# Attention bodies that never open a category behind the end of another, levelled projection work, and more buffers at both ends

**Profiler page.** One profiled execution on the slowest core, in us unless ns is written; L12 is line 12 of the kernel. 1 busy time (PEld: TensorE's weight loads), 2 busy tenths in 40 slices (PEclk: granted clock), 3 DMA queues, 4 the chain that ended last, 5 costly groups with the idle time before them and its releaser, 6 DMA issues.

```text
span 4413.4 us, 65732 instructions; the slowest of 8 cores (4394.0 to 4413.4 us)
## 1 busy us (share of the span) xinstructions
PE 4119.8 (93%) x26074; PEld 2088.6 (47%) x26074; DVE 1415.1 (32%) x2375; ACT 1148.0 (26%) x1366; POOL 179.3 (4%) x343
## 2 busy tenths in 40 slices
PE   7798898888885899999999999999999999999998
PEld 4555555555553344444444444444444444444444
DVE  0133333334346351135121212265212612121227
ACT  0166666666644211103101010102110210101010
POOL 0000000000000000000000000000000000000000
PEclk9999999999996899999999999999999999999999
DMA  8505041402103354476444444666445844444441
GB/s 142 92 3 96 8 90 23 75 11 51 28 11 68 81 124 72 72 149 134 84 79 73 80 74 79 112 134 166 86 73 115 166 82 80 73 80 73 79 80 77
DMA packets 62949, 360.86 MB, mean 82 GB/s; under 512 B 6848, under 2 KB 11328, under 8 KB 28224
## 3 DMA queue, kind: packets, MB, share of 16 engines
q0 software_dynamic: 48816, 302.31, 39.1%
q1 hardware_dynamic: 13840, 54.35, 3.6%
HBM read 637.94 MB, written 20.97 MB: 149 GB/s over the span
## 4 chain that ended last, share of the span: by engine, by line
PE 86%; DVE 7%; issue 3%; DMA 2%; ACT 2%; DVEq 0%; POOL 0%; ACTq 0%; POOLq 0%
PE ps L596 37%; PE ps L608 27%; PE ps L521 7%; PE ps L480 6%; PE ps L502 5%; PE ps L477 4%; DVE sb_arena L1104 2%; DVE ps L1086 2%; DMA sb_arena<-xt 2%; ACT sb_arena L926 1%; DVE sb_arena L1098 0%; DVE sb_arena L1207 0%; DMA sb_arena<-w_dn 0%; ACT sb_arena L1008 0%; PE ps L537 0%
## 5 line engine op out<-in xcount | busy, mean ns | idle before, releaser
L596 PE MATMUL ps<-sb_arena 128*128 128x512 bf16 x7680 | 1669.5, 380 | 15.8 <-ACT sb_arena L1008 13.3
L608 PE MATMUL ps<-sb_arena 128*128 128x512 bf16 x5632 | 1220.5, 380 | 5.4 <-DMA sb_arena<-w_dn 5.4
L596 PEld LDWEIGHTS ps<-sb_arena 128*128 128x128 bf16 x7680 | 751.5, 98 | 920.8 <-issue 24.6
L608 PEld LDWEIGHTS ps<-sb_arena 128*128 128x128 bf16 x5632 | 551.5, 98 | 671.5 <-issue 9.1
L934 ACT ACTIVATE sb_arena<-ps,sb_arena 128x1024 bf16<-128x1024 f32 (+1 forms) x630 | 645.2, 1065 | 378.1 <-PE ps L502 376.3
L521 PE MATMUL ps<-sb_arena 128*128 128x129 bf16 x5774 | 461.1, 229 | 160.2 <-DVE sb_arena L1104 105.6
L1018 ACT ACTIVATE sb_arena<-ps 128x512 f32<-128x512 f32 x256 | 152.3, 596 | 1386.4 <-PE ps L596 1386.4
L521 PEld LDWEIGHTS ps<-sb_arena 128*128 128x128 bf16 x5774 | 363.1, 101 | 306.1 <-issue 281.4
L480 PE MATMUL ps<-sb_arena 128*128 128x512 bf16 (+1 forms) x1408 | 368.6, 397 | 59.4 <-DMA sb_arena<-xt 45.7
L1250 DVE TENSOR_TENSOR sb_arena<-sb_arena 128x512 bf16<-128x512 f32 x256 | 176.6, 692 | 690.4 <-ACT sb_arena L1018 690.4
L1262 DVE TENSOR_TENSOR sb_arena<-sb_arena,ps 128x512 f32<-128x512 f32 x192 | 131.8, 686 | 456.5 <-PE ps L608 456.5
(11 more groups left out here) (71 smaller groups left out, 1123.0 us busy)
## 6 DMA issues: line engine op xcount, KB each, us to landing
sb_arena<-w_up POOLq DMA_DIRECT2D x64, 1024.0 KB, 8.6
sb_arena<-w_dn POOLq DMA_DIRECT2D x64, 1024.0 KB, 8.6
sb_arena<-xt POOLq DMA_DIRECT2D x84, 512.0 KB, 9.8
sb_arena<-w_gate POOLq DMA_DIRECT2D x32, 1024.0 KB, 10.4
sb_arena<-w_o POOLq DMA_DIRECT2D x32, 1024.0 KB, 23.4
sb_arena<-w_br POOLq DMA_DIRECT2D x16, 1024.0 KB, 8.6
sb_arena<-x_own SPq DMA_DIRECT2D x4, 4096.0 KB, 38.3
out<-sb_arena SPq DMA_DIRECT2D x16, 1024.0 KB, 4.1
```

Of the source, the lines that this page charges most:

```text
L596: mm = h.matmul(out=bank[bk], lhsT=w[:, c, :], rhs=x[:, c, :], start=(c == 0), stop=(c == n_c - 1))
L608: mm = h.matmul(out=bank[banks[b]], lhsT=source(8 * k + c, b), rhs=wv[:, c, :], start=(k == 0 and c == 0), stop=(k == 1 and c == 7))
```

**Old kernel.**

| what | us |
|---|---|
| lowest of the three runs | 4412.48 |
| profiled execution, its time | 4414.98 |
| profiled execution, span of its slowest core | 4413.4 |
| TensorE busy in it | 4119.8 (93%) |
| VectorE busy | 1415.1 (32%) |
| ScalarE busy | 1148.0 (26%) |
| granted TensorE clock, mean | 0.973 |

**Task.**

```python
proj = x @ w_in                      # q, k, v | sgu u, v | gates
q, k, v = ...                        # 8 heads, two maps of 64, values of 128
s = einsum(q, k) * 64 ** -0.5 - slope[h] * abs(i - j)     # both maps
p = softmax(s);  w = p[map 0] - lam * p[map 1]
attn = rms_norm(w @ v) * gain * (1 - lambda_init)
sg = u * (W_s @ layer_norm(v_sg) + b_s)                   # chunks of 128, gelu ahead
merged = gate0 * (attn @ w_branch_attn) + gate1 * (sg @ w_branch_sg)
x = layer_norm(alpha * x + merged @ w_o)
x = layer_norm(alpha * x + square(relu(x @ w_up)) @ w_down)
```

**Modification.**

- A body takes no first product of a category if it already holds a product; it may now take up to four where a category's four waiting products are alike, else three or two. The choice of products moves to a function of its own.
- Projection work is dealt out so that each body's estimated TensorE time is level over a head, and it goes ahead of the products where these open a category.
- In a body with a diagonal and another score step, the diagonal scores are issued first on TensorE.
- 11 buffers of exponentials in place of 10; the square in the closing pieces goes to the accumulator's own place.
- The first 16 quarters of far x use 14 places (six old, eight new ones in memory used later).
- In the passes, six up slots in place of four are multiplied with the first half of the tokens ahead of the transposes of the second half, and the last down products go through the first two blocks of tokens by column tile.

```diff
-N_E = 10
+N_E = 11
...
+def products_by_body(steps, products, n_batches):
+
+    out, done = [], 0
+    while len(out) < n_batches or done < len(products):
+        n = len(out)
+        waiting = 0
+        while done + waiting < len(products) and products[done + waiting]["e"] < 2 * n:
+            waiting += 1
+        alike = sum(s["cat_no"] == products[done]["cat_no"] for s in products[done:done + waiting]) if waiting else 0
+        most = len(products) if n >= n_batches else 2 if waiting < 4 else 4 if alike == 4 else 3
+        body = []
+        while done < len(products) and len(body) < most and products[done]["e"] < 2 * n:
+            if body and products[done]["first"] and n < n_batches:
+                break
+            body.append(done)
+            done += 1
+        out.append(body)
+    return out
+
+
+def projection_shares(steps, products, groups, by_body, first_body):
+
+    width = lambda s: s["q"][1] - s["q"][0]
+    shares = [0.0] * len(by_body)
+    for pos in range(6):
+        window = range(first_body[pos], first_body[pos + 1])
+        total = sum(unit_time(g) * units(g) for g in groups[pos + 2])
+        other = {n: 0.2 + sum(0.054 * width(s) for s in steps[2 * n:2 * n + 2])
+                 + sum(0.114 * width(products[i]) for i in by_body[n]) for n in window}
+        low, high = 0.0, 20.0
+        for _ in range(60):
+            level = (low + high) / 2
+            if sum(max(0.0, level - other[n]) for n in window) < total:
+                low = level
+            else:
+                high = level
+        for n in window:
+            shares[n] = max(0.0, high - other[n])
+    return shares
...
-        most = 2
-        if n < n_batches:
-            waiting = sum(1 for s in products[done:] if s["e"] < 2 * n)
-            if waiting >= 6:
-                most = 3
-        else:
-            most = len(products)
-        while done < len(products) and len(body["products"]) < most and products[done]["e"] < 2 * n:
-            body["products"].append(products[done]["product"])
-            done += 1
-
-        if queue:
-            target = total * (n + 1 - window[0]) / (window[1] - window[0])
...
+        owed += shares[n]
+        if n + 1 in first_body[1:7]:
+            owed += 10.0
...
+        begins = bool(chosen) and products[chosen[0]]["first"]
+        left = sum(unit_time(g) for g, _ in queue if g is open_group)
+        if open_group is not None and left <= owed + 0.25:
+            give(body["before"], -1.0)
+            if ready and n >= ready[0][1]:
+                body["after"].append(("out", ready.pop(0)[0]))
             else:
-                if ready and n >= ready[0][1]:
-                    body["before"].append(("out", ready.pop(0)[0]))
-                give(body["after"], True)
+                give(body["after"], 0.1)
+        elif open_group is not None:
+            give(body["before"] if begins else body["after"], 0.1)
         elif ready and n >= ready[0][1] and n < n_batches:
             body["before"].append(("out", ready.pop(0)[0]))
+            give(body["after"], 0.1)
+        else:
+            give(body["before"] if begins else body["after"], 0.1)
...
+    def scored_in(body):
+
+        return sorted(body["scores"], key=lambda e: (steps[e]["cat"] != "diag", e))
...
+        far_first = far + [at(up0 + 4 * K * i, [4, 512], BF16) for i in range(8)] + far[:2]
+        far_of = lambda q: far_first[q] if q < 16 else far[q % 6]
...
-                    for e in body["scores"]:
+                    for e in scored_in(body):
                         scores(e)
...
-                        early = 4 if qd == 0 else 0
+                        early = 6 if qd == 0 else 0
...
-                            for b in range(8):
-                                for ct in range(4):
+                            for b, ct in [(b, ct) for ct in range(4) for b in range(2)] + [
+                                    (b, ct) for b in range(2, 8) for ct in range(4)]:
...
-                        h.tensor_tensor(out=tB, in0=tA, in1=tA, op=ALU.mult).then_inc(closing, 1)
+                        h.tensor_tensor(out=o[:, 0, :, 0:128], in0=tA, in1=tA, op=ALU.mult).then_inc(closing, 1)
```

More of the change, by code:

```diff
@@ L79, in attention_steps @@
         s["e"] = e
+        s["begun"] = False
     for i, s in enumerate(products):
@@ L125, in bodies_of @@
 def bodies_of(steps, products, cats, groups):
     n_batches = (len(steps) + 1) // 2
-    bodies, done, pieces, ready = [], 0, [], []
     first_body = [next(s["e"] for s in steps if s["pos"] == pos) // 2 for pos in range(8)] + [n_batches]
[L130 to L137, removed]
-                assert not queue and open_group is None
-                queue = [(g, u) for g in groups[pos + 2] for u in range(units(g))]
-                spent, total = 0.0, sum(unit_time(g) for g, _ in queue)
-                window = (first_body[pos], first_body[pos + 1])
-        most = 2
-        if n < n_batches:
-            waiting = sum(1 for s in products[done:] if s["e"] < 2 * n)
-            if waiting >= 6:
-                most = 3
-        else:
-            most = len(products)
-        while done < len(products) and len(body["products"]) < most and products[done]["e"] < 2 * n:
-            body["products"].append(products[done]["product"])
-            done += 1
-        if queue:
-            target = total * (n + 1 - window[0]) / (window[1] - window[0])
[L156 to L182, removed]
-                if ready and n >= ready[0][1]:
-                    body["after"].append(("out", ready.pop(0)[0]))
-                elif queue:
-                    give(body["after"], True)
-            elif left:
-                give(body["before"] if starts else body["after"], True)
-            else:
-                if ready and n >= ready[0][1]:
-                    body["before"].append(("out", ready.pop(0)[0]))
-                give(body["after"], True)
@@ new lines, in bodies_of, with give @@
+    by_body = products_by_body(steps, products, n_batches)
+    shares = projection_shares(steps, products, groups, by_body, first_body)
+    bodies, pieces, ready, summed = [], [], [], {}
+    queue, open_group, owed = [], None, 0.0
+    for n, chosen in enumerate(by_body):
+        body = dict(scores=[e for e in (2 * n, 2 * n + 1) if e < len(steps)], before=[], products=chosen, after=[],
+                    ahead=[], pieces=[], roots=[])
+        for pos in range(6):
+            if n == first_body[pos]:
+                assert not queue and open_group is None
+                queue, owed = [(g, u) for g in groups[pos + 2] for u in range(units(g))], 0.0
+        owed += shares[n]
+        if n + 1 in first_body[1:7]:
+            owed += 10.0
+        def give(where, limit):
+            nonlocal open_group, owed
+            while queue and owed > limit:
+                g, u = queue.pop(0)
+                if where and where[-1][0] is g:
+                    where[-1][2] = u + 1
+                else:
+                    where.append([g, u, u + 1])
+                owed -= unit_time(g)
+                open_group = g if u < units(g) - 1 else None
+                if open_group is None:
+                    return
+        begins = bool(chosen) and products[chosen[0]]["first"]
[4 more added lines that the diff above has]
+                body["after"].append(("out", ready.pop(0)[0]))
+            else:
+                give(body["after"], 0.1)
+        elif open_group is not None:
+            give(body["before"] if begins else body["after"], 0.1)
@@ L193, in bodies_of @@
         elif ready and n >= ready[0][1] and n < n_batches:
             body["before"].append(("out", ready.pop(0)[0]))
+            give(body["after"], 0.1)
+        else:
+            give(body["before"] if begins else body["after"], 0.1)
+        while n + 1 in first_body[1:7] and queue:
+            give(body["after"], -1.0)
         near = any(steps[e]["cat"] == "diag" for e in body["scores"])
-        ends = [products[i] for i in body["products"] if products[i]["last"]]
+        ends = [products[i] for i in chosen if products[i]["last"]]
@@ L214, in bodies_of @@
         bodies.append(body)
-        n += 1
     used = {f: i for i, body in enumerate(bodies) for f, k in body["ahead"] + body["pieces"] if k == 3}
@@ L274, in build_nc @@
     rooted_in = {f for body in bodies for f in body["roots"]}
+    def scored_in(body):
+        return sorted(body["scores"], key=lambda e: (steps[e]["cat"] != "diag", e))
+    score_no = {e: n + 1 for n, e in enumerate(e for body in bodies for e in scored_in(body))}
     with ExitStack() as es:
@@ L297, in build_nc @@
         far = [at(64 * K + 4 * K * i, [4, 512], BF16) for i in range(6)]
+        slot_at = [128 * K, 128 * K + 20608, 104 * K]
+        up0 = 128 * K + 41216
+        far_first = far + [at(up0 + 4 * K * i, [4, 512], BF16) for i in range(8)] + far[:2]
+        far_of = lambda q: far_first[q] if q < 16 else far[q % 6]
```

(56 more changed lines are left out.)

**Forecast.** TensorE was taken to set the end. Gains of 75 + 12 + 15 + 9 + 5 = 116 us, less about 12 returning as waits for exponentials, gave 4412 - 104 = 4308 us, range 4255 to 4375.

**Effect.** Change in run time: -3.3%.

| | before | after |
|---|---|---|
| executions compared, us | 4412.48, 4412.97 | 4251.31, 4274.94, 4275.51 |
| ratio of after to before, 95% interval | | 0.967, 0.9596 to 0.9745 |
| profiled execution, its time, us | 4414.98 | 4274.94 |
| its core 3: span, us | 4413.4 | 4249.4 |
| its core 3: mean granted TensorE clock | 0.973 | 0.983 |

A forecast was written before the change was run, and what follows sets the result against it.

The forecast's parts named there:

- the sum for the bodies with projections: Attention bodies with projections: 75 us of TensorE's product stalls go, while about 12 us return as waits for exponentials.
- 75 us to go: Bodies with projections: of 160.2 us of product stalls over the whole run, 75 us disappear there.
- about 12: Taken off the summed gain: about 12 us come back as waits for exponentials.
- The last two heads: End of attention, nothing left to fill with and VectorE itself busy: only about 12 us gained, earlier diagonal scores included.
- The prologue: Waits for x before attention, 45.7 us: more far buffers use idle transfers and gain about 15 us.
- The passes: After attention: six early up slots gain about 9 us, reordered last down products most of a 5.4 us wait for w_dn.
- The way to the other side: Bodies too short for their exponentials: waits grow from 23.2 to about 80 us, time stays 4365 us; within 2%, chance 0.39.

**Why the prediction was right and where it was wrong.**

The words used here: a body is one round of the attention, two score steps, some products (exponentials times values) and a piece of projection; a category is the set of diagonal, lower or higher keys of one head and query tile, whose products gather in three PSUM banks; it opens with its first product, which may write these banks only when VectorE has evacuated the category before.

The main cause of the measured gain is the regrouping of the products. Before, 87 of 88 categories opened in a body right behind another's last products, so that TensorE stood behind VectorE's evacuations; afterwards 2 did. With the old choice of products and the old dealing of the projections both put back into the changed kernel it took 4366.6 us, against 4251.3 us with the new ones, and with only the dealing put back 4264.7 us. The choice of products alone is thus worth 102 us, the levelled dealing 13 us. The other parts of the change, taken together, are worth the remaining 46 us against the kernel before: with the old bodies its first score still came 26.2 us earlier and its passes were 14.3 us shorter.

- The direction and the place were right: most of the gain was forecast in the bodies that project, from stalls of the products behind evacuations, and these fell from 99.3 to 7.9 us there (core 3).
- The size was not. The forecast, 4308 us or 0.976 of the time before, lies outside the interval of the measured ratio, 0.9596 to 0.9745. The lowest execution, 4251.3 us, lies below the stated range of 4255 to 4375; the other two, 4274.9 and 4275.5 us, in which a pair of cores took some 24 us more, lie in it. On core 3 the span fell by 164.0 us, where 104 was forecast.
- The step that failed is the sum for the bodies with projections: "75 us to go", less "about 12" to come back, 63 in all. The stage became 110.7 us shorter (1113.0 to 1002.3 us). The waits as such do not explain it: those of the products fell by 91.4 us, other waits rose by 38.9 (39.9 to 78.8), which is 52.5 us net and less than forecast. The remaining 58.2 us are TensorE's busy time, less 54.6 us for all but the same work, and gaps too small for the list. The sum held only waits; TensorE's busy time, and with it the granted clock, had no term in it, although the clock stood in the window rows at 0.97. One minus the clock sums to 34.1 us of the stage before and to nothing after. That is an upper bound of its price: behind one opening the fall sums to 1.7 us and cost about 1.5.
- What came back was also misplaced. In these bodies the scores' waits for exponentials rose by 14.3 us, near the 12 forecast; the larger part of the rise, 28.4 us (6.2 to 34.6), is waits of other matmuls, nearly all of the projections, for VectorE to copy an earlier result out of its bank, which the forecast did not have.
- That the clock was the stalls' doing is shown twice. With only the choice of products put back (projections dealt as before in both) the stage took 1101.5 us in place of 1015.0 us, TensorE was busy 42.0 us more, and one minus the clock summed to 22.2 us in place of 0.0. And with evacuations taken away from the old bodies (parts of the sums left out, TensorE's work unchanged) that sum fell from 22.2 to 0.0 us, TensorE's busy time by 24.5 us and the stage by 68.2 us. The 11.9 us between the old bodies in the kernel before (34.1) and in the changed one (22.2) belong to parts of the change that were not taken singly: the eleventh buffer of exponentials and the order of the scores are among them.
- The rest of the busy time, 54.6 less at most 34.1 us, is only argued. A stall inside a run of products splits it: 8 of these matmuls take 0.62 us and 16 take 1.08, about 0.057 each, so that one by itself would take 0.220. With stalls too short for the list, TensorE stood ahead of products 194 times in this stage before and 27 times after; at 0.163 us each that is 27 us by this estimate, against 20.5 us or a little more to explain. A check at a clock of 1.00 on both sides: between the old bodies with evacuations taken away and the changed kernel it was 112 and 27 times, 14 us by the estimate, and the busy times differ by 16.3 us (932.3 and 915.9). The ends of matmuls are modelled in the profile, and no run isolated this.
- The last two heads: 12 us forecast, 13.5 measured. The stalls of the products there, 56.2 us, fell to 9.0, but the scores' wait for exponentials of diagonal steps rose from 8.2 to 46.4 us: VectorE is busy 103.5 of 140.1 us, and the wait changed its name. That little would come here, and why, was forecast.
- The prologue: 15 us forecast, 23.5 measured on core 3. The waits for x between 20 and 220 us fell by 16.6 us (28.3 to 11.7), as forecast; one minus the clock fell too, from 13.7 to 3.4 us over the prologue, and that was not counted. It is the same omission. No run took the far buffers back, so that this part is read from the two traces only.
- The passes: 14 us forecast, 16.3 measured. The waits behind the casts (3.9 us) and for w_dn (5.4) are gone, that behind the copies of the transposes fell from 13.3 to 9.6 us; no run took these edits back either.
- The way to the other side, waits of scores for exponentials growing from 23.2 to about 80 us with the time at 4365 us, came true in its first half (72.8 us behind those of diagonal steps), but 46.4 us of them stand in the last two heads, where VectorE is the busiest engine in either kernel. With the old order of the scores the waits were still 62.2 us and the time was 4257.0 us, so the order of the scores is not their main cause.

**What to carry to other kernels.**

Where a group of PSUM banks is gathered, evacuated and reused, put independent matmuls between the last product of one group and the first of the next; here it brought 1.2 us for each of 85 places, without a byte or a matmul less: 1.3 us each where projections were at hand to fill with, 0.6 us in the last two heads, where they were not. Price a stall of TensorE by more than its idle time: look whether the granted clock falls behind it, and add what that costs. When a regrouping has several rules, count in the schedule how many places each of them moves before reading an experiment that undoes one: with a single rule undone the loss was 58.9 of 101.9 us, since another had already moved 35 of the 85 places.

**What was not expected of the hardware.**

- In the kernel before, the granted clock fell to 0.60 and 0.55 over some 4 us (624 to 628 us on core 3) behind stalls of 1.79 and 0.45 us, and a few such places in each stretch of 200 us made its mean 0.97. After the change, where the longest wait of the stage is 1.5 us, it was 1.00 in the whole of it on core 3, and with the old bodies and fewer evacuations, where it is 1.4 us, too.
- In the profiled execution of after, cores 4 and 5 took about 24 us more than most of the others. Core 4 had a granted clock of 0.81 from 60 to 200 us, where core 3 had 1.00, and came to its first score at 202.4 us in place of 180.9; from there to the end it took 4071.0 us, core 3 4068.5. Core 4, then core 3, from 80 to 100 us:

```profile
80.00:100.00 20.00, 19.82 (x167) 12.93 (x167) 1.77 (x3) 1.20 (x2) 0.00 (x0) 0.81 1.05 170
```

```profile
80.00:100.00 20.00, 20.00 (x178) 12.43 (x176) 2.05 (x3) 1.79 (x3) 0.00 (x0) 1.00 1.05 171
```

This is not the fall behind a stall, as TensorE was busy 19.8 of 20 us. The Trainium skill, "TensorE: Matmul & The Clock Gate", section "Seeing it yourself", tells of a current limiter that grants a whole die 13/16 of the clock (81.2%) while three or more of its cores run dense matmuls. The value agrees. The rest does not: cores 6 and 7 of the same die came to their first scores at 176.6 and 178.6 us, so they were spared, and the passes, denser than the prologue, were not touched. The measurement decides; what set it off was not tried. Another profiled execution, of the new bodies with fewer evacuations, shows pairs of cores again: cores 6 and 7 at 0.81 from 300 to 1100 us, while cores 4 and 5 had 1.00, and cores 4 and 5 at 0.81 from 3400 to 4200 us, in the passes, while cores 6 and 7 had 1.00. In the profiled execution of after the stretch at 0.81 lies in the prologue, and the prologue makes 21.5 of the 24 us between core 4 and core 3.
